# A hybrid attention layer on eight cores: w_in laid out slab by slab, eight row sums of the modulation ahead of token group 1, squares of group 3 added by GpSimd

## The chip, the cores and the metric

The kernel runs on the eight cores of one Trainium2 chip. Each core works on one element of the batch (8) with its own copy of the weights, and no core waits for another. The time is that of the slowest core, in microseconds of the device; lower is better. A core has five engines that run side by side, each with its own queue of instructions in order: TensorE (PE, matmuls), VectorE (DVE), ScalarE (ACT), GpSimd (POOL) and SyncE (SP), which issues most of the DMA transfers. They wait for each other with semaphores.

## The reference, cut to what matters

```python
mod = silu(c) @ w_ada + b_ada                       # w_ada: 2048 x 6144
shift, scale, gate = split(mod, 3)
h = rms_norm(x, g_norm) * (1 + scale) + shift       # x: 2048 tokens x 2048
proj = h @ w_in                                     # 2048 x 9296
qa, ka, va, za, q_idx, k_idx, w_idx, qb, kb, vb, zb = split(proj, COL_SPLITS)
# q, k: rms norm per head of 128; two groups of 8 heads
ya = dsa_attention(qa, ka, va, q_idx, k_idx, w_idx) # index scores pick 256 keys a query
yb = moba_attention(qb, kb, vb)                     # own block + 3 past blocks of 256
y = concat([ya * silu(za), yb * silu(zb)]) @ w_out
out = x + gate * y
```

The change lies in what comes first: the norm of x, the modulation (shift and scale), and the projection of q_idx, which needs the modulated x of all tokens.

## The kernel before, in words

**Token groups.** The tokens are worked on transposed, in four groups G of 512 tokens. `x_tile(G, dh)` is 128 features (dh, 0 to 15) of one group. Group 0 lies in the tile RI, group 1 in the upper half of hT, group 2 later in RP (once w_ada is through it), group 3 later in RI. The modulated result, bf16, goes to hT.

**The norm.** For groups 0 and 1 ScalarE squares pairs of tiles (line 730) and TensorE adds them up with a matrix of ones (line 1227). For groups 2 and 3 ScalarE squares (line 742) into two buffers in turn, VectorE adds the squares of all 16 tiles into two sums, `xsum` (`sum_squares`, line 986: 14 adds of 128x512 float32), and TensorE makes the total of those two (`total`, line 1235). ScalarE makes the root (lines 748 and 750), VectorE multiplies each tile by it (`normalize`, line 970).

**The modulation.** shift and scale are wanted with features on partitions. So w_ada's first 4096 columns come transposed, as 32 transfers `load_ada(n)` of 1 MB through four buffers `adaw`, which lie in RP. `column(n)` on VectorE (line 977) multiplies one by silu(c), broadcast over partitions, and sums along the row. Two of them, n = 2 dh and 2 dh + 1, and two small instructions (lines 1007 and 1008) give Shv and Avec for the features dh. `load_ada(n)` waits for `column(n - 4)`. With Avec and Shv, ScalarE modulates groups 0 and 1 (line 757); groups 2 and 3 are shared by ScalarE (even dh) and VectorE (odd dh, line 993).

**The projection of q_idx.** It has 32 parts, (s, G) with s = 0 to 7, a slab of 128 columns of w_in, and the group; each is 16 matmuls of 128x512 (line 1250). The first eight, s = 0 to 3 with groups 0 and 1, run side by side, one matmul each for every dh as soon as that dh is modulated. Then come s = 4 to 7 for groups 0 and 1 as wholes, with `total(2)` ahead of the last one; then group 2, with `total(3)` after its fifth part; then group 3. After that the keys and the weights of the index (slab 8), and at 304 us the long part, whose order is written out in a table by costs.

**Slabs of w_in.** SP loads a slab as float32 in two halves (`load(n)`, line 528) into the two halves of stg, GpSimd casts each to bf16 into its place (`cast(n)`, line 675), and `load(n + 1)` waits for the casts of slab n, half by half. The transfer takes 128 columns out of rows of 9296, so each contiguous piece is 512 B.

**The order that is written out** for the front: SP takes turns, slab q, group 1's quarter q, w_ada block q, for q = 0 to 3; then blocks 4 to 31, with slab 4 behind block 27; then slab 5 and group 2's quarters with slabs 6 and 7; group 3's quarters; slabs 8 and 9. VectorE: the 16 normalizes of group 0, then for each dh a normalize of group 1 and the two row sums, then four casts out of PSUM, then for groups 2 and 3 the sums, normalizes and modulations. GpSimd: slabs 0 to 9.

Of the kernel before, what the change touches and what calls it, by code (L numbers as in the profile page):

```python
# [11 lines left out]
ALU = mybir.AluOpType  # L12
# [255 lines left out]
def build_nc():  # L268
# [12 lines left out]
    bsc_d = dram("bsc", [128, 16])  # L281
    bgate_d = dram("bgate", [1, D])
    g2_d = dram("g2", [128, 16])
    win_d = dram("w_in", [D, DIN])
    gains_d = dram("gains", [128, 5])
    wout_d = dram("w_out", [D, D])
    pow2_d = dram("pow2", [128, 16])
# [6 lines left out]
    win_v = win_d.rearrange("(dh dl) n -> dl dh n", dl=128)  # L294
    wout_v = wout_d.rearrange("(mh ml) n -> ml mh n", ml=128)
    y_v = y_d.rearrange("a p t -> p a t")

# [5 lines left out]
    with es:  # L303
# [83 lines left out]
        gains = small[:, 368:373]  # L387
# [5 lines left out]
               for b in (382, 406)]  # L393
# [42 lines left out]
        v_out = Sem("v_out")  # L436
        v_gated = Sem("v_gated")
        p_const = Sem("p_const")
        p_cast = Sem("p_cast")
        p_top = Sem("p_top")  # L440
        p_wo = Sem("p_wo")
        sems = [d_const, d_c, d_cb, *d_ada, *d_x[0], *d_x[1], *d_w, *d_qs[0], *d_qs[1], *d_qi, *d_ys, *d_yr, *d_gada, d_gb, *d_wo[0], *d_wo[1], *d_xo, *d_out,
                t_mod, t_x, t_proj, t_ring, t_acc, t_pv, t_out, a_mod, a_x, a_proj, a_sq, a_ring, a_rs, a_score,
                v_mod, v_ada, v_x, v_norm, v_proj, v_dg, v_top, v_mask, v_gate, v_pm, v_y, v_out, v_gated, p_const, p_cast, p_top, p_wo]

        def slab(n):

            if n < 8:
                return 4096 + 128 * n, 128, [(slabs[n], 0, 128)]
            if n == 8:  # L450
                return 5120, 80, [(wki[:, :, 0:64], 0, 64), (wki[:, :, 64:128], 0, 64), (wwi, 64, 80)]
            p, i = divmod(n - 9, 4)
            u = UNITS[p]
            return QB[u // 8][i] + 128 * (u % 8), 128, [(W[i], 0, 128)]
# [66 lines left out]

        def sp(e):
            def load(n):
                c0, ncol, casts = slab(n)
                for hf in range(2):
                    if n:
                        e.wait_ge(*p_cast.at(n - 1, hf))
                    e.dma_start(out=stg[hf][:, :, 0:ncol], in_=win_v[:, 8 * hf:8 * hf + 8, c0:c0 + ncol]).then_inc(*d_w[hf].up(n))

            def load_x(G, q):  # L530
                dst = xhigh[:, 4 * q:4 * q + 4, :] if G == 1 else xrp[q // 2][:, 4 * (q % 2):4 * (q % 2) + 4, :] if G == 2 else xlow[:, 4 * q:4 * q + 4, :]
# [31 lines left out]

            load_x2(0)
            load_x2(1)
            load(6)
            load_x2(2)
            load(7)
            load_x2(3)
            for q in range(4):  # L570
                e.wait_ge(*a_x.at(0, 4 * q + 3))
                load_x(3, q)
# [91 lines left out]
        def pool(e):  # L664
            e.memset(onesf[:, :], 1.0).then_inc(*p_const.up("ones"))
            e.memset(epsc, EPS).then_inc(*p_const.up("eps"))

            def cast(n):
                c0, ncol, casts = slab(n)
                for free in slab_free(n):  # L670
                    e.wait_ge(*free)
                for hf in range(2):
                    e.wait_ge(*d_w[hf].at(n))
                    for dst, s0, s1 in casts:
                        e.tensor_copy(out=dst[:, 8 * hf:8 * hf + 8, :], in_=stg[hf][:, :, s0:s1]).then_inc(*p_cast.up(n, hf))  # L675

            e.memset(kiT_hi[0:64, :], 0.0).then_inc(*p_const.up("ki_hi"))
            e.wait_ge(*p_const.at("ki_hi"))
            e.memset(kiT[64:128, :], 0.0).then_inc(*p_const.up("ki"))
            e.wait_ge(*p_const.at("ki"))  # L680
            for n in range(10):
                cast(n)
            for dh in (14, 15):
                e.wait_ge(*(a_x, v_x)[dh % 2].at(2, dh))
            for par in range(2):
                e.memset(Vv[par][:, :, 128:129], 1.0).then_inc(*p_const.up("vones"))
            for dh in (14, 15):
                e.wait_ge(*(a_x, v_x)[dh % 2].at(3, dh))
            e.memset(mbt[:, 0:64], 0.0).then_inc(*p_const.up("mbt"))
            e.wait_ge(*p_const.at("mbt"))  # L690
            e.memset(past, NEG).then_inc(*p_const.up("neg"))
            e.wait_ge(*p_const.at("neg"))
            for n in range(1, 8):
                e.memset(past[:, 2 * n:2 * n + 2, 0:n], 0.0).then_inc(*p_const.up("past"))
            for n in range(10, 13):
                cast(n)
            for ph in range(17):
                for p, s in ORDER[ph]:
                    if s[0] == "W":
                        if p < 15:  # L700
                            cast(13 + 4 * p + s[1])
                    elif s[0] == "R":
                        for tb in (p - 1, 16 - p):
                            a, slot, c0 = block_of(tb)
                            e.wait_ge(*a_score.at(tb, tb // 4))
                            if tb >= 2:
                                e.wait_ge(*v_top.at("range", tb))
                            e.affine_select(out=a[:, tb * 128:(tb + 1) * 128], in_=a[:, tb * 128:(tb + 1) * 128], pattern=[[-1, 128]],
                                            compare_op=ALU.is_ge, fill=NEG, base=0, channel_multiplier=1).then_inc(*p_top.up(tb))
            for cc in range(16):  # L710
                e.wait_ge(*t_proj.at(15, CHUNK_MAJOR[cc // 4 * 4 + 3]))
                for hf in range(2):
                    e.wait_ge(*d_wo[cc % 2][hf].at(cc))
                    e.tensor_copy(out=wob[:, 8 * hf:8 * hf + 8, cc * 128:(cc + 1) * 128], in_=stgo[cc % 2][hf]).then_inc(*p_wo.up(cc, hf))


        def act(e):
# [6 lines left out]
            def square(G, d2):  # L724
                e.wait_ge(*d_x[G % 2][d2 // 2].at(G))
                if G < 2:
                    if G or d2 >= 2:
                        e.wait_ge(*t_x.at("sq", *((G, d2 - 2) if d2 >= 2 else (G - 1, d2 + 6))))
                    dst = xsq[d2 % 2].rearrange("p (a t) -> p a t", a=2)
                    e.activation(out=dst, in_=x_pair(G, d2), func=AF.Square).then_inc(*a_x.up("sq", G, d2))  # L730
                else:
                    if d2 == 0 and G == 2:
                        e.wait_ge(*t_x.at("sq", 1, 7))
                    elif d2 == 0:
                        e.wait_ge(*t_x.at("ss", 2))
# [230 lines left out]
        def dve(e):  # L966
# [250 lines left out]
        def pe(e):  # L1217
# [286 lines left out]
def _in_maps(inputs):  # L1504
# [11 lines left out]
                      np.asarray(inputs["k_norm_b"], np.float32)[0]], axis=1).astype(np.float32)  # L1516
    pow2, cbf, biasc = _consts()
    w_ada_t = np.ascontiguousarray(w_ada[:, 0:2 * D].T.reshape(2, 16, 128, D).transpose(1, 0, 2, 3)).reshape(32, 128, D)
    w_ada_g = np.ascontiguousarray(w_ada[:, 2 * D:3 * D])
    maps = []  # L1520
    for b in range(8):
# [22 lines left out]
```

## Time and profile before

| | us |
|---|---|
| median of 3 runs | 2083.57 |
| lowest and highest | 2083.08 and 2085.06 |
| the profiled execution, its own time | 2081.79 |
| its span on the slowest core (6) | 2080.2 |
| spans of the eight cores | 2072.5 to 2080.2 |
| busy: TensorE matmuls | 1896.1 (91%) |
| busy: VectorE | 1194.7 (57%) |
| busy: ScalarE | 1177.7 (57%) |
| busy: GpSimd | 203.2 (10%) |

The span runs from the first to the last instruction of a core; the time has about 2 us around it. All stretches given below are counted from the span's start on core 6. The page's slices of 52 us show TensorE at 6, 5, 5, 7 and 8 tenths in the first five and at 9 nearly throughout from the seventh on; the DMA engines are at 9, 7, 9 and 9 tenths in the first four and at 1 to 4 for most of the rest. An engine that is idle and not the bottleneck costs nothing.

### The profile page before, as it was taken

How to read it: one execution, taken by the hardware profiler on the slowest of the kernel's cores; microseconds unless marked ns; L12 is line 12 of the kernel's file. 1: busy time of each engine (PE TensorE's matmuls, PEld its weight loads, DVE VectorE, ACT ScalarE, POOL GpSimd, SP SyncE). 2: the span in 40 equal slices, each digit the busy share in tenths (PEclk: the TensorE clock that was granted, in tenths of full speed). 3: DMA queues.
4: the chain of work that ended last, by engine and by line, in shares of the span. 5: the costliest groups of instructions: out<-in, count | busy, mean ns of one | idle time of the engine just before them, and what ended most of it. 6: DMA issues, size and time to landing. Idle time of an engine off the chain costs nothing.

```text
span 2080.2 us, 54586 instructions; the slowest of 8 cores (2072.5 to 2080.2 us)
## 1 busy us (share of the span) xinstructions
PE 1896.1 (91%) x19252; PEld 1246.1 (60%) x19252; DVE 1194.7 (57%) x2423; ACT 1177.7 (57%) x2267; POOL 203.2 (10%) x217
## 2 busy tenths in 40 slices
PE   6557899999999989898999999999999999989999
PEld 2112345666665748475665767867867868755444
DVE  2584722464647476575747485766755645655443
ACT  3223528787877777777877665565665665631000
POOL 1001110100000000001000001011010111420000
PEclk9657999999999999999999999999999999999999
DMA  9799331212111111212111113343342122784554
GB/s 266 230 338 304 96 108 47 64 38 55 47 52 52 30 52 35 69 28 70 35 50 47 48 48 81 103 127 95 98 129 71 43 83 63 192 237 137 152 154 143
DMA packets 237994, 214.16 MB, mean 103 GB/s; under 512 B 10658, under 2 KB 203426, under 8 KB 232098
## 3 DMA queue, kind: packets, MB, share of 16 engines
q1 hardware_dynamic: 224292, 189.69, 32.3%
q10 hardware_dynamic: 13440, 20.98, 2.7%
q8 instruction: 164, 2.69, 0.5%
q14 instruction: 98, 0.80, 0.1%
HBM read 185.47 MB, written 25.17 MB: 101 GB/s over the span
## 4 chain that ended last, share of the span: by engine, by line
PE 70%; DVE 10%; issue 8%; DMA 6%; ACT 5%; SPq 1%; DVEq 0%; POOL 0%; ACTq 0%; POOLq 0%
PE ps L1350 19%; PE ps L1354 15%; PE ps L1331 10%; PE ps L1400 5%; PE ps L1375 5%; PE ps L1414 4%; PE ps L1250 3%; DMA RP<-w_ada_t 3%; PE ps L1378 2%; DVE M L1178 2%; PE ps L1427 2%; DMA stg<-w_in 1%; DVE bmT L977 1%; ACT P L863 1%; PE ps L1360 1%
## 5 line engine op out<-in xcount | busy, mean ns | idle before, releaser
L1354 PE MATMUL ps<-hT,W 128*128 128x512 bf16 x2048 | 514.5, 381 | 29.9 <-DVE RP L1100 23.4
L863 ACT ACTIVATE P<-ps,small 128x512 bf16<-128x512 f32 (+3 forms) x640 | 396.1, 623 | 239.9 <-PE ps L1375 156.8
L1350 PE MATMUL ps<-W,hT 128*128 128x128 bf16 x8192 | 529.5, 219 | 0.0
L1350 PEld LDWEIGHTS ps<-W,hT 128*128 128x128 bf16 x8192 | 477.5, 98 | 19.7 <-issue 11.0
L1354 PEld LDWEIGHTS ps<-hT,W 128*128 128x128 bf16 x2048 | 187.1, 98 | 213.6 <-issue 48.5
L1146 DVE TENSOR_TENSOR P<-P,mask 128x512 bf16<-128x512 bf16 (+1 forms) x320 | 208.7, 659 | 161.3 <-ACT P L863 159.5
L1178 DVE TENSOR_SCALAR_CACHE_REDUCE M<-RI,small 128x384 uint8<-128x384 f32 (+7 forms) x196 | 282.4, 1473 | 0.1
L675 POOL CAST W<-stg 128x1024 bf16<-128x1024 f32 x136 | 142.7, 1074 | 1360.9 <-PE ps L1350 672.5
L1375 PE MATMUL ps<-RP 128*128 128x128 bf16 x2176 | 258.6, 219 | 13.2 <-ACT EX L907 5.0
L1400 PE MATMUL ps<-RP,P 128*128 128x129 bf16 x2176 | 230.4, 220 | 18.8 <-DVE P L1146 9.2
L1375 PEld LDWEIGHTS ps<-RP 128*128 128x128 bf16 x2176 | 178.9, 98 | 68.9 <-issue 33.1
L1414 PE MATMUL ps<-RI 128*128 128x512 bf16 (+3 forms) x640 | 203.6, 348 | 17.7 <-ACT P L863 6.6
L1400 PEld LDWEIGHTS ps<-RP,P 128*128 128x128 bf16 x2176 | 156.8, 98 | 74.8 <-issue 36.3
L907 ACT ACTIVATE EX<-ps 128x512 bf16<-128x512 f32 (+3 forms) x320 | 166.4, 542 | 55.4 <-PE ps L1414 51.6
L1100 DVE SCALAR_TENSOR_TENSOR RP<-ps,small,sd 128x512 bf16<-128x512 f32 x128 | 95.7, 747 | 129.1 <-ACT sd L885 127.0
L1115 DVE TENSOR_TENSOR RP<-ps,sd 128x512 bf16<-128x512 f32 x64 | 44.2, 690 | 171.2 <-ACT sd L899 171.2
L1250 PE MATMUL ps<-hT,W 128*128 128x512 bf16 x256 | 83.0, 492 | 52.8 <-ACT hT L757 52.8
L1331 PE MATMUL ps<-hT,RI 128*128 128x512 bf16 x512 | 122.6, 383 | 1.5 <-DMA W<-y_s 1.5
L907 ACT ACTIVATE RI<-ps 128x512 bf16<-128x512 f32 (+3 forms) x200 | 102.0, 536 | 26.4 <-PE ps L1414 23.2
L874 ACT ACTIVATE sqt<-ps 128x512 bf16<-128x512 f32 x128 | 76.5, 598 | 54.3 <-PE ps L1354 41.4
L880 ACT ACTIVATE sd<-ps,small 128x512 f32<-128x512 f32 x128 | 87.7, 686 | 31.6 <-PE ps L1360 27.5
L1378 PE MATMUL ps<-bmT,cbf_s 128*128 128x128 bf16 x704 | 101.8, 219 | 0.0
(147 smaller groups left out, 2003.7 us busy)
## 6 DMA issues: line engine op xcount, KB each, us to landing
stg<-w_in SPq DMA_DIRECT2D x144, 512.0 KB, 5.0
RP<-w_ada_t SPq DMA_DIRECT2D x32, 1024.0 KB, 9.6
M<-w_ada_g SPq DMA_DIRECT2D x64, 256.0 KB, 3.2
bmT<-x SPq DMA_DIRECT2D x42, 256.0 KB, 3.7
out<-sd ACTq DMA_DIRECT2D x42, 256.0 KB, 3.9
RI<-xt SPq DMA_DIRECT2D x8, 1024.0 KB, 13.9
stg<-w_out SPq DMA_DIRECT2D x16, 512.0 KB, 5.9
M<-w_out SPq DMA_DIRECT2D x16, 512.0 KB, 6.9
```

Source lines behind the costliest of these rows:

```text
L863: e.activation(out=Pt[k % 4][:, 128 * b0:512], in_=PS[n % 3][:, 128 * b0:512], func=AF.Exp, bias=biasc[:, 16 * h + v:16 * h + v + 1], scal ...
L907: e.activation(out=rts[nl % 16][:, 0:cw], in_=PS[n % 3][:, 0:cw], func=AF.Relu).then_inc(*a_ring.up(n))
L1146: e.tensor_tensor(out=Pt[k % 4][:, 128 * b0:512], in0=Pt[k % 4][:, 128 * b0:512], in1=maskv[:, mo:mo + 128 * (4 - b0)], op=ALU.mult).then_ ...
L1178: e.tensor_scalar(out=junk[:, c0:c0 + 128 * (tb + 1)], in0=sa, scalar1=r["mid"], scalar2=None, op0=ALU.is_ge, op1=ALU.add, accum_out=r["cn ...
L1250: ins = e.matmul(out=PS[QI_BANK[n]], lhsT=slabs[s][:, dh, :], rhs=hT[:, dh, G * 512:(G + 1) * 512], start=(dh == 0), stop=(dh == 15))
L1331: ins = e.matmul(out=PS[3 + nt % 3], lhsT=y, rhs=wob[:, mh, dc * 512:(dc + 1) * 512], start=(mh == 0), stop=(mh == 15))
L1350: ins = e.matmul(out=bank[:, qh * 128:(qh + 1) * 128], lhsT=hT[:, dh, tb * 128:(tb + 1) * 128], rhs=W[r][:, dh, :], start=(dh == 0), stop= ...
L1354: ins = e.matmul(out=bank, lhsT=W[r][:, dh, :], rhs=hT[:, dh, i * 512:(i + 1) * 512], start=(dh == 0), stop=(dh == 15))
L1375: ins = e.matmul(out=region, lhsT=kT[a % 2][:, i * 128:(i + 1) * 128], rhs=qT[a % 2][:, tb * 128:(tb + 1) * 128], start=True, stop=not pas ...
L1378: ins = e.matmul(out=region, lhsT=ident_bf[:, 8 * tb + i // 2:8 * tb + i // 2 + 1].to_broadcast([128, 128]), rhs=bmT[a % 2], start=False, ...
L1400: ins = e.matmul(out=o_half[b // 2][:, b % 2, 0:129], lhsT=Pt[k % 4][:, b * 128:(b + 1) * 128], rhs=Vv[a % 2][:, 4 * j + b - v, 0:129], st ...
L1414: e.matmul(out=bank[:, 0:cw], lhsT=qi[slot][:, col:col + 128], rhs=(kiT, kiT_hi)[hg % 2][:, ch * 512:ch * 512 + cw], start=True, stop=True ...
```

## The change

**w_in is laid out slab by slab** on the host: `w_in_s` holds 72 slabs of 128 partitions x 2048 numbers, in which a half slab is one piece of 4 KB for each partition; the 80 columns of the index's keys and weights go to `w_in_i`. `slab(n)` no longer gives a column offset.

**Eight row sums go first.** VectorE does `columns(dh)` for dh = 0 to 3 ahead of the first normalize of group 1, and from there after each normalize(1, dh) the row sums of dh + 4. Normalizes 12 to 15 stand at the end, without row sums.

**The squares of group 3 are added by GpSimd** (`tensor_tensor` with the new semaphore `p_x`), behind the cast of slab 7 and ahead of that of slab 8. VectorE adds those of group 2 alone.

**On SP** group 2's third quarter is loaded ahead of slab 6 and its last ahead of slab 7, instead of behind them.

```diff
-win_d = dram("w_in", [D, DIN])
+wsl_d = dram("w_in_s", [72, 128, D])
+widx_d = dram("w_in_i", [128, 16, 80])
...
 def load(n):
-    c0, ncol, casts = slab(n)
+    ncol, casts = slab(n)
+    src = widx_d if n == 8 else wsl_d[n - (n > 8), :, :].rearrange("p (a n) -> p a n", a=16)
...
-        e.dma_start(out=stg[hf][:, :, 0:ncol], in_=win_v[:, 8 * hf:8 * hf + 8, c0:c0 + ncol]).then_inc(*d_w[hf].up(n))
+        e.dma_start(out=stg[hf][:, :, 0:ncol], in_=src[:, 8 * hf:8 * hf + 8, :]).then_inc(*d_w[hf].up(n))
...
 load_x2(0)
 load_x2(1)
+load_x2(2)
 load(6)
-load_x2(2)
+load_x2(3)
 load(7)
-load_x2(3)
...
-for n in range(10):
+for n in range(8):
+    cast(n)
+for d2 in range(1, 8):
+    e.wait_ge(*a_x.at("sq", 3, d2))
+    for h in range(2):
+        if d2 > 1:
+            e.wait_ge(*p_x.at("sum", 3, d2 - 1, h))
+        e.tensor_tensor(out=xsum[h], in0=xsum[h], in1=xsq[d2 % 2][:, 512 * h:512 * (h + 1)], op=ALU.add).then_inc(*p_x.up("sum", 3, d2, h))
+for n in range(8, 10):
     cast(n)
...
-for dh in range(16):
-    normalize(1, dh)
+def columns(dh):
     column(2 * dh)
     column(2 * dh + 1)
...
+for dh in range(4):
+    columns(dh)
+for dh in range(16):
+    normalize(1, dh)
+    if dh < 12:
+        columns(dh + 4)
...
+sum_squares()
 for G in (2, 3):
-    sum_squares(G)
     for dh in range(16):
         normalize(G, dh)
```

The rows of VectorE's queue behind the normalizes of group 0 (RI is group 0, hT group 1, RP a block of w_ada), before:

```order
L970 TENSOR_TENSOR RI<-RI,sd 128x512 x16
L970 TENSOR_TENSOR hT<-hT,sd 128x512
L977 SCALAR_TENSOR_TENSOR bmT,small<-RP,mask 128x2048 x2
L1007 TENSOR_TENSOR small<-small 128x1
L1008 TENSOR_SCALAR small<-small 128x1
L970 TENSOR_TENSOR hT<-hT,sd 128x512
```

And in the changed kernel:

```order
L978 TENSOR_TENSOR RI<-RI,sd 128x512 x16
L985 SCALAR_TENSOR_TENSOR bmT,small<-RP,mask 128x2048 x2
L1013 TENSOR_TENSOR small<-small 128x1
L1014 TENSOR_SCALAR small<-small 128x1
L985 SCALAR_TENSOR_TENSOR bmT,small<-RP,mask 128x2048 x2
```

The first row sums stand right behind group 0, four pairs of them, and only then the first normalize into hT. The end of the same loop, up to the casts of the first projections (P and M from PSUM), in the changed kernel:

```order
L978 TENSOR_TENSOR hT<-hT,sd 128x512
L985 SCALAR_TENSOR_TENSOR bmT,small<-RP,mask 128x2048 x2
L1013 TENSOR_TENSOR small<-small 128x1
L1014 TENSOR_SCALAR small<-small 128x1
L978 TENSOR_TENSOR hT<-hT,sd 128x512 x4
L1026 CAST P<-ps 128x16x32 x2
```

Four normalizes of group 1 now stand behind the last row sum, where there was none. GpSimd's queue around the adds (sqt and yt are the two sums, mask holds the squares, the casts into M and bmT are slab 8), as a piece of the difference:

```order
 L675 CAST EX<-stg 128x1024 x4
 L675 CAST mask<-stg 128x1024 x4
+L688 TENSOR_TENSOR sqt<-sqt,mask 128x512
+L688 TENSOR_TENSOR yt<-yt,mask 128x512
+L688 TENSOR_TENSOR sqt<-sqt,mask 128x512
```

The new rows, 14 in all, stand between the cast of slab 7 and that of slab 8.

## Rows read from the trace of the kernel before

**Rows 1.** Stages: start and end, length, busy time of each engine, DMA share
```profile
core 6: us, PE busy (x) PEld busy (x) DVE busy (x) ACT busy (x) POOL busy (x), PEclk, DMA share, GB/s
20.00:54.00 34.00, 21.26 (x43) 8.68 (x43) 11.35 (x17) 13.79 (x14) 6.28 (x6) 0.88 0.98 282
62.80:77.00 14.20, 6.70 (x8) 2.52 (x8) 4.77 (x4) 3.13 (x4) 0.00 (x0) 0.63 0.06 12
90.00:140.00 50.00, 28.13 (x67) 8.35 (x68) 45.56 (x58) 13.46 (x18) 0.00 (x0) 0.57 1.00 344
```

**Rows 2.** Chain of waits: start, duration, what (row sum or transfer)
```profile
50.75 11.72 DMA hT<-xt
...
98.34 2.31 DVE bmT L977 x2
...
147.49 2.31 DVE bmT L977 x2
...
155.72 14.12 DMA RP<-w_ada_t
```

**Rows 3.** VectorE's timeline: start, duration, line, operation, idle time before it
```profile
33.62 11.18 DVE L970 TENSOR_TENSOR RI<-RI,sd 128x512 f32<-128x512 f32 x16 [12.69 <-ACT sd L750]
72.13 0.69 DVE L970 TENSOR_TENSOR hT<-hT,sd 128x512 f32<-128x512 f32 x1 [27.34 <-ACT sd L750]
...
77.80 0.68 DVE L970 TENSOR_TENSOR hT<-hT,sd 128x512 f32<-128x512 f32 x1
...
83.46 0.68 DVE L970 TENSOR_TENSOR hT<-hT,sd 128x512 f32<-128x512 f32 x1
...
173.12 0.26 DVE L1008 TENSOR_SCALAR small<-small 128x1 f32<-128x1 f32 x1
```

**Rows 4.** TensorE's timeline
```profile
174.50 3.57 PE L1250 MATMUL ps<-hT,W 128*128 128x512 bf16 x8 [2.93 <-ACT hT L757]
177.86 14.62 PE L1250 MATMUL ps<-hT,EX 128*128 128x512 bf16 x64
...
236.86 2.05 PE L1235 MATMUL ps<-sqt,onesf 128*128 128x512 f32 x2 [7.06 <-DVE yt L986]
...
278.49 3.62 PE L1299 MATMUL ps<-hT,M 128*128 128x512 bf16 x16
```

**Rows 5.** ScalarE's timeline, the last two modulations of groups 0 and 1
```profile
173.54 0.81 ACT L757 ACTIVATE hT<-RI,small 128x512 bf16<-128x512 f32 x1 [4.99 <-DVE small L1008]
174.26 0.80 ACT L757 ACTIVATE hT<-hT,small 128x512 bf16<-128x512 f32 x1
```

**Rows 6.** SP's timeline, the issue of block 0
```profile
19.86 0.79 SPq L538 DMA_DIRECT2D RP<-w_ada_t  x1
```

**Rows 7.** VectorE's timeline, the adds of group 3's squares
```profile
226.06 0.69 DVE L986 TENSOR_TENSOR sqt<-sqt,mask 128x512 f32<-128x512 f32 x1 [2.56 <-ACT mask L742]
...
227.28 1.10 DVE L986 TENSOR_TENSOR sqt<-sqt,mask 128x512 f32<-128x512 f32 x1
...
236.03 0.68 DVE L986 TENSOR_TENSOR yt<-yt,mask 128x512 f32<-128x512 f32 x1
```

**Rows 8.** DMA of 100:140, 600:700, 1990:2040 (packets, MB, share), then landing in 20:54
```profile
q1 hardware_dynamic: 1898, 13.82, 99.9%
...
q1 hardware_dynamic: 8016, 4.65, 16.7%
...
q1 hardware_dynamic: 2094, 3.80, 30.8%
...
RP<-w_ada_t SPq DMA_DIRECT2D x4, 1024.0 KB, 11.3
```

**Rows 9.** Groups of GpSimd: count, busy time, mean ns, idle time before them
```profile
L675 POOL CAST W<-stg 128x1024 bf16<-128x1024 f32 x136 | 142.7, 1074 | 1360.9 <-PE ps L1350 672.5 <-PE ps L1354 592.6 <-DMA stg<-w_in 59.2
...
L708 POOL TENSOR_SCALAR_AFFINE_SELECT RI<-RI 128x128 f32<-128x128 f32 x16 | 4.7, 294 | 61.6 <-DVE small L1061 58.2 <-DVE small L1063 3.4
```

**Rows 10.** GpSimd's timeline, the last cast of slab 8
```profile
231.52 0.75 POOL L675 CAST bmT<-stg 128x128 bf16<-128x128 f32 x1
```

More of the change, by code:

```diff
@@ L292, in build_nc @@
     y_d = dram("y_s", [8, 128, L], BF16, kind="Internal")
-    win_v = win_d.rearrange("(dh dl) n -> dl dh n", dl=128)
     wout_v = wout_d.rearrange("(mh ml) n -> ml mh n", ml=128)
@@ L438, in build_nc @@
         p_const = Sem("p_const")
+        p_x = Sem("p_x")
         p_cast = Sem("p_cast")
@@ L443, in build_nc @@
                 t_mod, t_x, t_proj, t_ring, t_acc, t_pv, t_out, a_mod, a_x, a_proj, a_sq, a_ring, a_rs, a_score,
-                v_mod, v_ada, v_x, v_norm, v_proj, v_dg, v_top, v_mask, v_gate, v_pm, v_y, v_out, v_gated, p_const, p_cast, p_top, p_wo]
+                v_mod, v_ada, v_x, v_norm, v_proj, v_dg, v_top, v_mask, v_gate, v_pm, v_y, v_out, v_gated, p_const, p_x, p_cast, p_top, p_wo]
         def slab(n):
             if n < 8:
-                return 4096 + 128 * n, 128, [(slabs[n], 0, 128)]
+                return 128, [(slabs[n], 0, 128)]
             if n == 8:
[L451 to L454, printed above, removed]
+                return 80, [(wki[:, :, 0:64], 0, 64), (wki[:, :, 64:128], 0, 64), (wwi, 64, 80)]
+            return 128, [(W[(n - 9) % 4], 0, 128)]
         def slab_free(n):
@@ L668, in cast @@
             def cast(n):
-                c0, ncol, casts = slab(n)
+                ncol, casts = slab(n)
                 for free in slab_free(n):
@@ L736, in square @@
                     elif d2 >= 3:
-                        e.wait_ge(*v_x.at("sum", G, d2 - 2))
+                        e.wait_ge(*(v_x if G == 2 else p_x).at("sum", G, d2 - 2, 1))
                     elif d2 == 1 and G == 3:
-                        e.wait_ge(*v_x.at("sum", 2, 7))
+                        e.wait_ge(*v_x.at("sum", 2, 7, 1))
                     for h in range(2):
@@ L978, in column, with sum_squares @@
                                        accum_out=(shraw, scraw)[w][:, dh:dh + 1]).then_inc(*v_ada.up(n))
-            def sum_squares(G):
+            def sum_squares():
                 for d2 in range(1, 8):
-                    e.wait_ge(*a_x.at("sq", G, d2))
+                    e.wait_ge(*a_x.at("sq", 2, d2))
                     for h in range(2):
                         if d2 > 1:
-                            e.wait_ge(*v_x.at("sum%d" % h, G, d2 - 1))
-                        e.tensor_tensor(out=xsum[h], in0=xsum[h], in1=xsq[d2 % 2][:, 512 * h:512 * (h + 1)], op=ALU.add).then_inc(*v_x.up("sum%d" % h, G, d2))
-                        v_x.value["sum", G, d2] = v_x.count
+                            e.wait_ge(*v_x.at("sum", 2, d2 - 1, h))
+                        e.tensor_tensor(out=xsum[h], in0=xsum[h], in1=xsq[d2 % 2][:, 512 * h:512 * (h + 1)], op=ALU.add).then_inc(*v_x.up("sum", 2, d2, h))
             def modulate(G, dh):
@@ L1232, in total @@
                 e.wait_ge(*evacuated(8 * G - 8))
-                e.wait_ge(*v_x.at("sum", G, 7))
+                e.wait_ge(*(v_x if G == 2 else p_x).at("sum", G, 7, 1))
                 for h in range(2):
@@ L1518, in _in_maps @@
     w_ada_t = np.ascontiguousarray(w_ada[:, 0:2 * D].T.reshape(2, 16, 128, D).transpose(1, 0, 2, 3)).reshape(32, 128, D)
+    rows = w_in.reshape(16, 128, DIN)
+    starts = [4096 + 128 * n for n in range(8)] + [QB[u // 8][i] + 128 * (u % 8) for u in UNITS for i in range(4)]
+    w_in_s = np.stack([np.ascontiguousarray(rows[:, :, c0:c0 + 128].transpose(1, 0, 2)).reshape(128, D) for c0 in starts])
+    w_in_i = np.ascontiguousarray(rows[:, :, 5120:5200].transpose(1, 0, 2))
     w_ada_g = np.ascontiguousarray(w_ada[:, 2 * D:3 * D])
@@ L1526, in _in_maps @@
             "bsh": lay(b_ada[0:D]), "bsc": lay(b_ada[D:2 * D]), "bgate": np.ascontiguousarray(b_ada[2 * D:3 * D][None, :]),
-            "g2": lay(g_norm), "w_in": w_in, "gains": np.ascontiguousarray(gains), "w_out": w_out,
+            "g2": lay(g_norm), "w_in_s": w_in_s, "w_in_i": w_in_i, "gains": np.ascontiguousarray(gains), "w_out": w_out,
             "pow2": pow2, "cbf": cbf, "biasc": biasc,
```

## The prediction

> **What bounds the kernel now.** I read the stages first, then the chain of waits, then each engine's timeline. From 304 us on TensorE has work almost without a break, and the order of that part is not changed: whatever the front part gains or loses is passed on one for one. I call a 1 MB piece of w_ada a block (0 to 31) and one of w_in a slab.
>
> The front has three places that the change touches. **First, the stream of the modulation.** The blocks come through four buffers, and a buffer is free only after a row sum on VectorE (line 977). VectorE stands idle from 44.8 us to 72.13 us, because its next instruction in order is normalize(1, 0), which waits for the root of token group 1 [rows 3]. Four blocks are asked for by then and no fifth can be: between 62.8 and 77 us the DMA engines are busy 6% of the time [rows 1]. From 90 to 140 us they run at 344 GB/s, share 1.00, and VectorE waits for blocks instead: row sum 9 starts at 98.34 us, row sum 25 at 147.49 [rows 2], so a block takes 49.15 / 16 = 3.07 us, while an undisturbed round of VectorE (a normalize, two row sums, two small ones) takes 83.46 - 77.80 = 5.66 us, less than two blocks, 6.14 [rows 3]. The chain of waits is a string of w_ada transfers up to 155.72 + 14.12 = 169.8 us [rows 2]. I call T the moment the last column of A is ready, 173.38 us [rows 3]; the last 8 of the first matmuls then run to 177.86, T + 4.5 [rows 4]. **Second and third, the totals** of the squares of groups 2 and 3: before the latter TensorE idles 7.06 us until VectorE's last add, which ends at 236.7 us [rows 4, 7].
>
> **Part 1: row sums ahead of group 1.** Nothing is added; 8 row sums move from behind normalize(1, 0) into VectorE's idle time. After normalize(0, 15) at 44.8 us, row sum 0 takes 2.31 us [rows 2, 3], and SP asks for block 4 at 47.2 us instead of 75. The queue then still holds the last x and w_in transfers, so it never empties: the stream is set by bytes alone up to block 31. From row sum 3 on each waits for its block. The first use of group 1 is pushed behind row sum 7, to about 76 us, which costs nothing, since T doesn't hang on it in the new order: VectorE's own work behind row sum 7 is 12 x 5.66 = 67.9 us and would be done near 144 us; the stream is later and stays the bound.
>
> Now the stream. Before, its first part (x of groups 0 and 1, four slabs, four blocks) ends at 50.75 + 11.72 = 62.5 us [rows 2]. **Part 2, the w_in layout,** turns pieces of 512 B into pieces of 4 KB. Stretches of nearly one size give 13.82 MB in 99.9% of 40 us for 8 KB pieces (1,898 packets, 7.3 KB on average), 346 GB/s; 4.65 MB in 16.7% of 100 us for 512 B (8,016 packets, 580 B), 278 GB/s; 3.80 MB in 30.8% of 50 us for 2 KB pieces of x, 247 GB/s [rows 8]. A slab of 1.05 MB costs 3.77 us now. Pieces of 4 KB are not in the trace; I bound them by the last and the first, 4.25 and 3.03 us, and take the middle rate, 297 GB/s, as their size lies between: 3.53 us, a gain of 0.24 us a slab, 1.0 for four (from 1.9 lost to 3.0 won). The DMA share from 20 to 54 us is 0.98 [rows 1]; with fewer pieces to issue the holes may close: 0.7 us (0 to 1.3). So the first part ends at 62.5 - 1.0 - 0.7 = 60.8 us. Then come 28 blocks at 3.07, 86.0 us, and one slab among them, 3.5: block 31 lands at 150.3 us instead of 169.8. **Gain 19.5 us** (15.1 to 22.6). The later slabs gain nothing: GpSimd's casts into W wait for TensorE in 672.5 + 592.6 of the 1,360.9 us they wait, and for the transfers in 59.2, at the start [rows 9].
>
> The Trainium skill, "DMA: Bandwidth & Descriptors", Specifications, puts the smallest transfer that still runs at line rate at 512 B. By that the layout gives nothing, since 512 B meets it; the rows of this case disagree, 278 against 346 GB/s. What it would make of the time is rival (c).
>
> **The price at the end of the stream.** The new loop does normalize(1, dh) and then the row sums of dh + 4, so at T four normalizes of group 1 (12 to 15) are still to come. ScalarE has seven modulations left, 0.72 us apart [rows 5], and TensorE 28 matmuls where it had 8. The first starts after a normalize (0.68), a modulation (0.81) and the hand-overs, T + 1.7 [rows 3, 5]. The first 8 go at 0.446 us each as before, 3.57 us, the other 20 at 14.62 / 64 = 0.228 us, 4.6 us: half the duration is the higher of the two clock levels, which TensorE had by 177.9 us, once it worked without holes [rows 4]. The stage ends at T + 9.8 instead of T + 4.5. **Loss 5.3 us**; with the high level throughout ScalarE's last modulation sets T + 7.0, a loss of 2.5; at the low one throughout (28 x 0.446), 9.7.
>
> **Part 3: squares of group 3 on GpSimd.** What starts these adds is ScalarE, whose squares of group 3 stand behind its modulations of group 2; the first add can start no earlier than now, 226.06 us on the old time scale [rows 7]. VectorE was idle then, so taking the adds off it frees nothing on the path. Its 14 adds end at 236.7 us, some 1.8 us of it lost to the casts of slab 8 beside them (1.10 us instead of 0.69) [rows 7, 10]. GpSimd shows no add of two tensors. Nearest rows: a cast that reads the same 4 KB a partition takes 1.07 us, half of it 0.54, if one operand alone counts; the affine select of 128 columns takes 0.294, four of them 1.18 [rows 9]. I take 1.1 us, by the bytes read: 14 x 1.1 = 15.4 us, ending at 241.5. **Loss 4.8 us** at the second total, where TensorE's idle time grows from 7.1 to 11.9 us. Lower end: as fast as undisturbed VectorE, paced by ScalarE's squares, a gain of 1.8; upper end 14 x (1.18 + 0.1 for a hand-over), a loss of 7.3. The Trainium skill, "GPSIMD Engine Reference", 3.1 Elementwise, has an fp32 add of 2,048 columns at 4,497 ns there against 2,293 on VectorE and advises against it; a quarter, 1.12 us (an estimate from that page), would make the loss 5.0, and it speaks against this part of the change.
>
> Behind the adds in GpSimd's queue stand the casts of slabs 8 and 9. Slab 8 was cast by 232.3 us [rows 10] and will be near 246 on the old scale, while TensorE reads it from 278.5 us [rows 4]; SP's load of slab 9 waits for that cast, and what follows it on SP waits for group 3's modulation in any case. If that cover were gone it would cost the excess alone. On SP, x2(2) and x2(3) pass ahead of slabs 6 and 7, which costs nothing: slab 7 should be cast near 173 us, and TensorE, out of the first 8 projections at T + 9.8 = 164, needs it six projections of 3.5 us later, near 185; the squares of group 2 are paced by those projections through ScalarE's queue, not by the x transfers.
>
> **The sum**, on the profiled execution (span 2080.2 us, its own time 2081.8, the median of the runs shown 2083.6): -19.5 + 5.3 + 4.8 = **-9.4 us**, so 2083.6 - 9.4 = **2074.2 us**. With all ends together: -22.6 + 2.5 - 1.8 = -21.9, and -15.1 + 9.7 + 7.3 = +1.9.
>
> **Rivals.** (a) *GpSimd hides in ScalarE's pace*: adds of 0.6 us or less. Then -19.5 + 5.3 - 1.8 = -16.0, 2067.6 us. For it: a one-input cast goes at 1 ns a column [rows 9]. Against it: the second operand. 0.13. (b) *Part 1 doesn't do what it says*: the hole in the stream stays in part, because block 0 lands only with the others near 60 us, sharing the engines with them; block 4 then comes some 5 us late: -4.4, 2079.2 us. Against it: block 0 is asked for at 19.86 us [rows 6], and the four blocks take 11.3 us at the median to land [rows 8]. 0.08. (c) *The layout gives 0*, as by the page's rule of 512 B: each slab still 3.77 us, so the first part ends at 61.8 and block 31 lands at 61.8 + 86.0 + 3.8 = 151.6 us, a gain of 18.2 and in sum -8.1, 2075.5 us. 0.12. (d) *The other side, slower*: an add on GpSimd carries a fixed cost, as the cast of only 128 columns, 0.75 us, hints [rows 10]. At 0.75 + 1.07 = 1.82 us the chain of adds takes 25.5 us instead of 10.7, a loss of 14.8: -19.5 + 5.3 + 14.8 = +0.6, 2084.2 us; at 2.1 us an add, +4.5, 2088.1 us. It decides from 1.78 us an add. Against it: the cast of 1,024 columns takes 1.07 with its fixed cost in it. 0.07.
>
> **How the numbers follow.** The forecast has 0.60, the rivals 0.13, 0.08, 0.12 and 0.07. The range of 8 in 10 leaves out only the corners in which several ends meet: 2063 to 2083. About 0.2%, 4.2 us, is what a measurement of this kernel can tell from no change. Faster by more: nearly all of the forecast, (a) and (c), half of (b): 0.84. Within: 0.11. Slower by more: half of (d) and the corner of low clock and slow pieces: 0.05.
>
> **What would show it.** Right: DMA share near 1 from 20 to 150 us; the last row sum near 150; 28 matmuls of the first projections behind T; an idle time of 12 us before the second total, put down to GpSimd; from there on the same profile, moved forward by 9 to 10 us. Wrong: a DMA hole behind 60 us (b), adds well off 1.1 us (a, d), slabs not faster than 3.77 us (c), or TensorE waiting for a cast of slabs 5 to 8, which I hold to be covered.

## The result and the profile after

The changed kernel takes **0.9978 of the time before, 95% interval 0.9968 to 0.9987**: 4.6 us less, 2.7 to 6.7, on 2083.6 us. The forecast was 9.4 us less, 0.9955. The ratio compares undisturbed runs; the plain median of all 14 runs of the changed kernel, 2093.39 us, has disturbed ones in it and can't be set beside 2083.57. The profiled execution took 2080.49 us; its slowest core, core 4, has a span of 2078.9 us, the eight cores 2064.0 to 2078.9.

The row of TensorE and that of the DMA engines in the page's 40 slices, after:

```profile
PE   7458799999998989898989999999999999989999
...
DMA  8997231201111111102111113333332113684444
```

The second DMA slice (52 to 104 us), in which the hole of before lay, rose from 7 to 9 tenths; the fourth fell from 9 to 7, since the stream ends earlier. From the sixth slice on TensorE is full as before. The stages of core 4, cut finer than in [rows 1] (start and end, length, busy time of each engine, TensorE's clock, DMA share, GB/s):

```profile
core 4: us, PE busy (x) PEld busy (x) DVE busy (x) ACT busy (x) POOL busy (x), PEclk, DMA share, GB/s
20.00:44.00 24.00, 20.12 (x41) 8.33 (x39) 10.83 (x17) 11.89 (x12) 5.79 (x5) 0.86 1.00 331
44.00:54.00 10.00, 6.63 (x9) 2.52 (x8) 8.77 (x9) 2.00 (x2) 6.99 (x3) 0.66 0.68 204
54.00:64.00 10.00, 2.80 (x5) 1.18 (x5) 0.63 (x1) 2.00 (x2) 1.66 (x2) 0.64 1.00 339
64.00:90.00 26.00, 11.79 (x25) 3.76 (x24) 21.24 (x27) 5.06 (x7) 0.00 (x0) 0.63 0.98 327
90.00:140.00 50.00, 27.09 (x64) 7.98 (x64) 43.76 (x57) 12.15 (x16) 0.00 (x0) 0.57 1.00 337
```

The hole of before (6% between 62.8 and 77 us) is gone. A new, smaller one stands at 44 to 54 us: share 0.68. What happens there is seen on three engines. VectorE (start, duration, line, operation, idle time before it), and behind it its last two row sums:

```profile
33.34 11.08 DVE L978 TENSOR_TENSOR RI<-RI,sd 128x512 f32<-128x512 f32 x16 [11.07 <-ACT sd L758]
44.35 2.28 DVE L985 SCALAR_TENSOR_TENSOR bmT<-RP,mask 128x2048 bf16<-128x2048 f32 x1
...
46.74 2.93 DVE L985 SCALAR_TENSOR_TENSOR bmT<-RP,mask 128x2048 bf16<-128x2048 f32 x1
...
49.78 0.80 DVE L1013 TENSOR_TENSOR small<-small 128x1 f32<-128x1 f32 x1
...
63.37 2.29 DVE L985 SCALAR_TENSOR_TENSOR bmT<-RP,mask 128x2048 bf16<-128x2048 f32 x1 [10.39 <-DMA RP<-w_ada_t]
...
153.56 2.29 DVE L985 SCALAR_TENSOR_TENSOR bmT<-RP,mask 128x2048 bf16<-128x2048 f32 x1 [0.58 <-DMA RP<-w_ada_t]
...
156.68 0.26 DVE L1014 TENSOR_SCALAR small<-small 128x1 f32<-128x1 f32 x1
156.87 3.21 DVE L978 TENSOR_TENSOR hT<-hT,sd 128x512 f32<-128x512 f32 x4
```

GpSimd: the casts of slab 2, and the first and the last of the 14 adds:

```profile
42.48 8.09 POOL L675 CAST W<-stg 128x1024 bf16<-128x1024 f32 x2 [7.02 <-DMA stg<-w_in_s]
...
215.19 1.27 POOL L688 TENSOR_TENSOR sqt<-sqt,mask 128x512 f32<-128x512 f32 x1 [35.64 <-ACT mask L750]
...
231.08 1.27 POOL L688 TENSOR_TENSOR yt<-yt,mask 128x512 f32<-128x512 f32 x1
```

SP, the loads of slab 3, of the last quarter of group 1 and of the blocks behind it:

```profile
47.60 3.37 SPq L528 DMA_DIRECT2D stg<-w_in_s  x2
51.02 0.43 SPq L533 DMA_DIRECT2D hT<-xt  x1
```

Before, the same two casts stood in VectorE's pause, behind its last normalize, and took 1.04 us each (core 6):

```profile
44.72 1.04 POOL L675 CAST W<-stg 128x1024 bf16<-128x1024 f32 x1 [8.89 <-DMA stg<-w_in]
46.46 1.04 POOL L675 CAST W<-stg 128x1024 bf16<-128x1024 f32 x1 [0.70 <-DMA stg<-w_in]
```

Now they take 8.09 us together (5.4 to 8.2 on the eight cores). VectorE's normalizes and row sums lie over them, and slab 3, with all that stands behind it on SP, waits for them. Row sum 0 starts right behind group 0, as meant; row sum 3 gets its block at 63.4 us, row sum 31 at 153.56 (170.0 on core 6 before, 168.1 at the median of the cores). T is 156.68 + 0.26 = 156.9 us.

TensorE: the matmuls behind T, and the second total (line 1248; before it [rows 4] had 7.06 us idle, put down to VectorE):

```profile
159.71 7.44 PE L1263 MATMUL ps<-hT,W 128*128 128x512 bf16 x27 [4.32 <-ACT hT L765]
166.99 13.98 PE L1263 MATMUL ps<-hT,EX 128*128 128x512 bf16 x63
...
232.49 2.04 PE L1248 MATMUL ps<-sqt,onesf 128*128 128x512 f32 x2 [14.24 <-POOL yt L688]
```

The cores differ by several us among themselves, in the front and behind it: in the profile after, the long part takes from 1770.1 to 1778.6 us, depending on the core, with the same instructions in it. A whole run tells a change of 3 us badly. So beside each ratio I give the front, as the median over the eight cores of the profiled execution: when row sum 31 starts, when the stage of the first eight projections ends, when the second total starts, TensorE's idle time before it, and when the long part starts. Differences in the text are made of unrounded values.

| kernel | row sum 31 | stage ends | second total | idle before it | long part | ratio of the time |
|---|---|---|---|---|---|---|
| before | 168.1 | 175.5 | 234.5 | 7.4 | 302.0 | 1 |
| changed | 153.8 | 166.6 | 232.0 | 14.2 | 299.3 | 0.9978 (0.9968 to 0.9987) |
| a_part3_undone | 154.6 | 166.7 | 225.6 | 7.6 | 292.3 | 0.9954 (0.992 to 0.9988) |
| b_part3_alone | 167.3 | 175.2 | 240.7 | 13.8 | 307.7 | 1.0013 (0.9984 to 1.0042) |
| c_layout_alone | 163.1 | 170.6 | 229.6 | 7.2 | 296.5 | 0.9961 (0.9918 to 1.0003) |
| h_rowsums_alone | 155.9 | 169.2 | 227.8 | 7.7 | 295.0 | 0.995 (0.9935 to 0.9965) |
| d_wait_cast | 150.8 | 163.5 | 227.9 | 14.3 | 295.9 | 0.9976 (0.9943 to 1.0009) |
| f_norms_early | 154.5 | 162.1 | 226.9 | 14.2 | 294.2 | 0.9945 (0.993 to 0.996) |
| i_two | 154.6 | 162.3 | 220.2 | 7.6 | 287.7 | 0.9911 (0.9897 to 0.9924) |
| g_all_three | 150.6 | 158.7 | 216.5 | 7.4 | 284.2 | 0.991 (0.9894 to 0.9927) |

### The profile page after: what moved, and what is told of

The parts are those of the page before. It is cut to its first block, busy times and chain, and to the rows that moved or that the text cites. A ratio compares the mean times of both kernels' runs of the same rounds, so it can differ in the third digit from the quotient of the medians.

```text
span 2078.9 us, 54367 instructions; the slowest of 8 cores (2064.0 to 2078.9 us)
## 1 busy us (share of the span) xinstructions
PE 1879.7 (90%) x19033; PEld 1247.4 (60%) x19252; DVE 1186.0 (57%) x2409; ACT 1176.0 (57%) x2267; POOL 224.6 (11%) x231
## 4 chain that ended last, share of the span: by engine, by line
PE 70%; DVE 9%; issue 9%; DMA 7%; ACT 4%; POOL 1%; SPq 0%; DVEq 0%; ACTq 0%; another core or an unknown queue 0%; POOLq 0%
PE ps L1363 19%; PE ps L1367 15%; PE ps L1344 10%; PE ps L1413 6%; PE ps L1388 5%; DMA RP<-w_ada_t 4%; PE ps L1427 3%; PE ps L1263 3%; PE ps L1391 2%; DVE M L1191 2%; PE ps L1440 2%; DMA stg<-w_in_s 1%; ACT P L871 1%; PE ps L1373 1%; DVE RP L1113 1%
## 5 line engine op out<-in xcount | busy, mean ns | idle before, releaser
L1367 PE MATMUL ps<-hT,W 128*128 128x512 bf16 x1960 | 498.6, 381 | 32.9 <-DVE RP L1113 25.2
L675 POOL CAST W<-stg 128x1024 bf16<-128x1024 f32 x136 | 148.3, 1116 | 1345.1 <-PE ps L1363 674.2
L1388 PE MATMUL ps<-RP 128*128 128x128 bf16 x2176 | 257.9, 219 | 15.3 <-ACT EX L915 5.0
L1427 PE MATMUL ps<-RI 128*128 128x512 bf16 (+3 forms) x556 | 173.9, 343 | 18.1 <-ACT P L871 6.1
L1263 PE MATMUL ps<-hT,W 128*128 128x512 bf16 x251 | 78.7, 478 | 49.5 <-ACT hT L765 49.2
```

What stands on the lines that cost most here:

```text
L1367: ins = e.matmul(out=bank, lhsT=W[r][:, dh, :], rhs=hT[:, dh, i * 512:(i + 1) * 512], start=(dh == 0), stop=(dh == 15))
L1388: ins = e.matmul(out=region, lhsT=kT[a % 2][:, i * 128:(i + 1) * 128], rhs=qT[a % 2][:, tb * 128:(tb + 1) * 128], start=True, stop=not pas ...
L1427: e.matmul(out=bank[:, 0:cw], lhsT=qi[slot][:, col:col + 128], rhs=(kiT, kiT_hi)[hg % 2][:, ch * 512:ch * 512 + cw], start=True, stop=True ...
```

## Experiments

### a_part3_undone: the squares of group 3 back on VectorE

```diff
-for n in range(8):
-    cast(n)
-for d2 in range(1, 8):
-    e.wait_ge(*a_x.at("sq", 3, d2))
...
-for n in range(8, 10):
+for n in range(10):
     cast(n)
...
-sum_squares()
 for G in (2, 3):
+    sum_squares(G)
```

> The changed kernel with part 3 undone: VectorE adds the squares of group 3 again. Theory: a chain of 14 adds of 1.22 us on GpSimd costs 17.2 us where VectorE's costs 10.7, and TensorE's idle time ahead of the second total grew from 7.1 to 14.2 us; undone, that idle time is back near 7 us and the time is 6.5 to 7.2 us below the changed kernel, about 11.5 us below the kernel before (ratio 0.9945). Rival: the idle time is ScalarE's pace in squaring, and moving the adds back changes nothing (ratio 0.9978).

Measured: 0.9954, with an interval that overlaps the changed kernel's, so the whole time alone doesn't tell the two apart; at the front, the long part starts at 292.3 instead of 299.3 us, 7.0 us earlier. The idle time before the second total is again VectorE's, here on core 3:

```profile
228.66 2.04 PE L1240 MATMUL ps<-sqt,onesf 128*128 128x512 f32 x2 [7.28 <-DVE yt L986]
```

What follows: part 3 costs the changed kernel 7.0 us of the front, nearly all of it in that one idle time (14.2 against 7.6).

### b_part3_alone: only the adds on GpSimd, on the kernel before

```diff
-for n in range(10):
+for n in range(8):
+    cast(n)
+for d2 in range(1, 8):
+    e.wait_ge(*a_x.at("sq", 3, d2))
...
+for n in range(8, 10):
     cast(n)
```

> The kernel before with part 3 alone: the squares of group 3 added by GpSimd, old layout, old order of row sums. Theory: a pure loss of 6.5 to 7.2 us, ratio 1.0033, with an idle time of 14 us ahead of the second total. Rival: the loss was special to the shifted front part (slabs and adds closer together), and here it is 2 us or less (ratio 1.001).

Measured: 1.0013, whose interval excludes neither no change nor the expected 1.0033; at the front + 5.7 us, idle time 13.8 instead of 7.4 (core 0):

```profile
241.04 2.05 PE L1245 MATMUL ps<-sqt,onesf 128*128 128x512 f32 x2 [14.28 <-POOL yt L688]
```

From both sides part 3 is a loss, 5.7 and 7.0 us of the front.

### c_layout_alone: only the slabs' layout, on the kernel before

```diff
-win_d = dram("w_in", [D, DIN])
+wsl_d = dram("w_in_s", [72, 128, D])
+widx_d = dram("w_in_i", [128, 16, 80])
...
-        e.dma_start(out=stg[hf][:, :, 0:ncol], in_=win_v[:, 8 * hf:8 * hf + 8, c0:c0 + ncol]).then_inc(*d_w[hf].up(n))
+        e.dma_start(out=stg[hf][:, :, 0:ncol], in_=src[:, 8 * hf:8 * hf + 8, :]).then_inc(*d_w[hf].up(n))
```

> The kernel before with the w_in layout alone. Theory: pieces of 4 KB move at 330 to 340 GB/s, as the changed kernel's first stretch shows, so each of the first four slabs takes some 0.65 us less and slab 4 as well; the root of group 1 and the last row of A come 3 us earlier, ratio 0.9985. Rival: 512 B is already enough for line rate, and the time doesn't move (ratio 1.000).

Measured: 0.9961, with an interval that just reaches 1; row sum 31 starts 5.0 us earlier, the long part 5.5. The layout alone brings more than I gave it. In its trace the first normalize of group 1 starts at 65.5 us at the median of the cores, before at 69.8, and the hole lies some 4 us earlier. It is hardly shorter: added up over stretches of 1 us with a share below one half, the DMA engines are idle for 11.6 us at the median, before for 12.0. Core 3, which has one of the two shortest holes (8.7 us):

```profile
63.61 0.69 DVE L970 TENSOR_TENSOR hT<-hT,sd 128x512 f32<-128x512 f32 x1 [18.59 <-ACT sd L750]
```

```profile
54.00:64.00 10.00, 4.17 (x10) 1.44 (x8) 0.39 (x1) 3.32 (x4) 1.04 (x1) 1.00 0.43 166
```

### h_rowsums_alone: only the row sums ahead of group 1

The changed kernel with w_in in its old layout and the squares of group 3 on VectorE; the row sums' order and SP's are the changed kernel's.

```diff
-src = widx_d if n == 8 else wsl_d[n - (n > 8), :, :].rearrange("p (a n) -> p a n", a=16)
...
+win_v = win_d.rearrange("(dh dl) n -> dl dh n", dl=128)
...
-for n in range(8, 10):
+for n in range(10):
     cast(n)
```

> Part 1 alone: eight row sums ahead of group 1, with w_in in its old layout (pieces of 512 B) and VectorE adding the squares of group 3. By the prediction: the stream is set by bytes alone, row sum 31 starts at 168.1 - 17.8 + some 3 us of the starved casts, near 153.5; tail + 5.3. By what the other runs add up to (layout alone moved row sum 31 by 5.0 us, both together by 13.5 to 14.3): row sum 31 near 159, the long part starts near 297, ratio about 0.9975. A third case, part 1 nearly worthless on its own (the hole stays): row sum 31 later than 163, ratio 1.00 or above, since the tail of 5 us is still paid.

Measured: 0.995; row sum 31 at 155.9, between my two numbers; the long part at 295.0 us, 7.0 earlier than before and 2.0 earlier than I expected by adding up. Its casts of slab 2 are starved too (core 1), but the DMA engines don't run dry:

```profile
44.37 6.22 POOL L675 CAST W<-stg 128x1024 bf16<-128x1024 f32 x2 [7.08 <-DMA stg<-w_in]
```

```profile
44.00:54.00 10.00, 2.78 (x5) 1.17 (x4) 7.26 (x8) 2.00 (x2) 6.22 (x2) 0.72 1.00 292
54.00:64.00 10.00, 4.13 (x7) 1.41 (x6) 1.62 (x2) 2.00 (x2) 2.08 (x2) 0.84 0.99 301
```

With a, c and the kernel before this makes a square of parts 1 and 2, in the start of the long part: neither 302.0, layout 296.5, row sums 295.0, both 292.3. (What is called row sums here includes the order of the loads on SP.) The layout is worth 5.5 us alone and 2.8 on top of the row sums; the row sums are worth 7.0 alone and 4.3 on top. The two don't add up, by 2.7 us. They don't share the hole of before, since the layout alone hardly shortens it. With both, the queue is worked off so fast that the starved casts open a new hole (share 0.59 to 0.69 from 44 to 54 us on the cores of a), which h doesn't have (0.95 to 1.00). Closing that hole is worth 3.3 us (d, against the changed kernel) or 3.5 us (g against i), about what is missing.

### d_wait_cast: the first row sum waits for the cast of slab 2

```diff
+e.wait_ge(*p_cast.at(2, 1))
 for dh in range(4):
     columns(dh)
```

> The changed kernel with one wait more: VectorE's row sum 0 waits until GpSimd has cast slab 2. Theory: in the changed kernel the early row sums, which read two float32 operands, hold up GpSimd's casts of slab 2 (8.1 us for two instead of 2.1), slab 3 is asked for 5 to 6 us late, and the DMA engines run at a share of 0.68 from 44 to 54 us, a hole of 3.2 us. With the wait the casts take 1.04 us each, the hole closes, block 31 lands 2.5 to 3 us earlier (row sum 31 starts near 150.5 on the slowest core instead of 153.6), and the time is some 3 us below the changed kernel (ratio 0.9964). Rival: the hole comes from the order of the queue or the landing of slab 2, and a further wait leaves it or makes it worse (ratio 0.9978 or above).

Measured: 0.9976, as the changed kernel, with an interval too wide to see 3 us. The mechanism is plain in the trace (core 6): GpSimd's two casts take 3.29 us, SP asks for slab 3 at 46.33 us instead of 47.60 and is done with it in 1.31 us instead of 3.37, and the share of 44 to 54 us is 0.98. Over the eight cores the pair of casts takes 2.7 to 4.5 us, the share is 0.87 to 1.02 (changed: 0.62 to 0.90), and group 1's last quarter is asked for at 47.4 us at the median instead of 51.0.

```profile
43.95 3.29 POOL L675 CAST W<-stg 128x1024 bf16<-128x1024 f32 x2 [6.96 <-DMA stg<-w_in_s]
```

```profile
46.33 1.31 SPq L528 DMA_DIRECT2D stg<-w_in_s  x2
```

```profile
44.00:54.00 10.00, 4.43 (x6) 2.02 (x7) 7.72 (x10) 2.00 (x2) 3.25 (x3) 0.66 0.98 300
```

Row sum 31 starts 3.0 us earlier at the median, though row sum 0 starts 3 us later. The long part starts 3.3 us earlier; that median holds two cores, 6 and 7, that fell behind only after the second total (304.9 and 305.8 us), and by the other six it is 4.5. That the whole kernel gains by it isn't shown.

### f_norms_early: normalizes 12 to 15 spread over the loop

```diff
-for dh in range(16):
+for dh in range(12):
     normalize(1, dh)
-    if dh < 12:
-        columns(dh + 4)
+    if dh % 3 == 2:
+        normalize(1, 12 + dh // 3)
+    columns(dh + 4)
```

> The changed kernel with one more edit: normalizes 12 to 15 of group 1 no longer stand behind the last row sum, but one each behind normalizes 2, 5, 8 and 11. My theory: the tail at the end of the stream (28 matmuls and 7 modulations behind T, the stage of the first eight projections ending at T + 9.9 in the median of the cores) is there only because of these four; the first eight now end near T + 4.5 as in the kernel before, and the start of the long part moves from 299.2 us (median of the cores of the changed kernel) to about 294.5; ratio about 0.9955. Rival: four rounds of VectorE grow from 5.7 to 6.4 us, over two blocks (6.14), and the stream waits for buffers: T slips by up to 1 us and half of the gain is left. Second rival: the tail is covered by something else (the casts out of PSUM, slabs 5 to 8), and the second total stays where it was: start of the long part within 1 us of the changed kernel.

Measured: 0.9945; row sum 31 starts 0.7 us later at the median (154.5 against 153.8), less than the cores differ by, the stage of the first eight ends 7.6 us behind its start instead of 12.8 (7.4 before), and the long part starts 5.1 us earlier. On core 0 the stage ends at 162.01 us. VectorE has T there at 158.2 us, so that is T + 3.8:

```profile
152.72 9.45 PE L1264 MATMUL ps<-hT,W 128*128 128x512 bf16 x35 [4.86 <-ACT hT L765]
162.01 13.98 PE L1264 MATMUL ps<-hT,EX 128*128 128x512 bf16 x63
```

The first rival, that half of the gain is lost in longer rounds, falls: a slip of up to 0.7 us stands against 5.1 won. So does the second.

### g_all_three and i_two: the three edits together, with and without the wait

g is the changed kernel with the edits of a, d and f; i has those of a and f.

```diff
-e.wait_ge(*p_cast.at(2, 1))
 for dh in range(4):
     columns(dh)
```

> The changed kernel with three edits together: VectorE adds the squares of group 3 again (GpSimd casts slabs only), the first row sum waits for GpSimd's cast of slab 2, and normalizes 12 to 15 of group 1 go early. My theory: the three are independent and add up on the front: 299.2 (changed kernel) - 7.0 (squares) - 3.0 (hole in the stream closed) - 4.7 (tail) = 284.5 us for the start of the long part, 17.5 us earlier than the kernel before (302.0), ratio about 0.9918. Rival: the wait's 3 us don't arrive, since VectorE starts its row sums later by it: 287.5 us. Second rival: something else becomes late behind the earlier first projections (a slab's cast, the squares of group 2), which would show as a new idle time of TensorE between 160 and 230 us.

> The same as g_all_three without the wait for the cast of slab 2. My theory: the starved casts hold slab 3 back by 3 us as in the changed kernel, the DMA engines are busy about 0.7 of 44 to 54 us, and the long part starts 3 us later than in g_all_three, near 287.5 us; ratio about 0.9932. The rival (the wait costs what it wins): no difference between the two.

Measured: g 0.991, i 0.9911; long part at 284.2 and 287.7 us, against 284.5 and 287.5 expected. Row sum 31 starts 4.0 us earlier in g. No new wait of TensorE shows up. In g row sum 3 has its block at 60.94 us (core 6), in the changed kernel at 63.37 (core 4):

```profile
60.94 2.29 DVE L977 SCALAR_TENSOR_TENSOR bmT<-RP,mask 128x2048 bf16<-128x2048 f32 x1 [5.53 <-DMA RP<-w_ada_t]
```

Between g and i the run time shows no difference, though the front shows 3.5 us; the noise of the long part is of that size, so the worth of the wait in the whole stays open. Both beat the kernel before by 0.9% (g 0.73 to 1.06%), and their intervals lie wholly below the changed kernel's.

## Why the prediction was right and wrong

**Its frame held in the main.** What the front gains or loses is passed on, but "one for one" is not shown: in h, f and i the time fell by 10.4, 11.5 and 18.5 us and the front by 7.0, 7.8 and 14.3, each time below the ratio's interval. Why is open. (The front is read from one execution each.) The measured 4.6 us lies within the recorded range, on its side of faster, but it is barely half of the forecast. By the front (medians), row sum 31 gains 14.3, the tail takes back 5.3, the way from there to the second total 6.5 (its idle time grew by 6.8), and 0.3 us are won behind that total: 14.3 - 5.3 - 6.5 + 0.3 = 2.8 us, where the prediction had 19.5 - 5.3 - 4.8 = 9.4. Two terms were mis-sized. (The ratio's 4.6 us and the front's 2.8 differ by less than the ratio's interval is wide.)

**The stream: 19.5 predicted, 14.3 measured.** The step that failed is "The queue then still holds the last x and w_in transfers, so it never empties". It emptied: share 0.68 from 44 to 54 us. The reason is a resource that the prediction didn't look at. VectorE's idle time, into which the row sums moved, was also the time in which GpSimd cast slab 2: before, VectorE ended its normalizes at 44.8 us and the cast came then. Now the row sums follow on without a gap and the casts wait. Both engines lose time by each other, GpSimd far more: row sum 1, started at 46.74 us, takes 2.93 instead of 2.28 us and the small sum at 49.78 takes 0.80 instead of some 0.16, each some 0.65 longer, and the second ends at 50.58, where the pair of casts ends too (42.48 + 8.09 = 50.57). SP can't ask for slab 3 before its half of stg is free, and group 1's last quarter and block 3 stand behind that load. For the same reason "SP asks for block 4 at 47.2 us" was wrong in itself: block 4 stands behind all of these on SP, whose issues of blocks begin again at 51.50 us (core 4; 48.17 in d, core 6). d and g show the cause by taking it away: row sum 31 at 150.8 and 150.6, 3.0 (d against changed) and 4.0 us (g against i) earlier. The Trainium skill, "SBUF — State Buffer", Who interferes with whom, says that a VectorE instruction with two inputs from SBUF contends with a GpSimd instruction that reads SBUF, over ports that they share by an exclusive lock. Normalizes and row sums have two such inputs, and the trace agrees with contention: 8.09 us for two casts of 1.04. The casts of slab 2 stood in VectorE's gap in the trace before, at 44.72 and 46.46 us, and could have been seen there.

The rest of that term comes from the core on which I read it. I took the end of the stream from the slowest core, 6, whose row sum 31 started at 170.0 us; the median of the cores was 168.1. On the median the prediction comes to 19.5 - 1.9 = 17.6 us, and d, with the hole closed, gains 168.1 - 150.8 = 17.3. So with the casts out of the way the byte count comes out, but partly by luck, since two of its terms were off in opposite directions. A block takes 3.11 us ((153.56 - 63.37 - 3.2) / 28 with slab 4 at 3.2) instead of 3.07, 1.0 us in all; and a slab is cheaper than I said.

**Part 2, the slab: 3.53 us predicted.** Its own stretch, 550 to 650 us of the changed kernel, where about four fifths of the bytes are slabs in pieces of 4 KB and the rest comes in smaller ones (packets, MB, share):

```profile
q1 hardware_dynamic: 1861, 5.07, 15.3%
```

5.07 MB in 15.3 us are 331 GB/s, near the upper bound, not the middle rate: by that a slab takes 1.05 / 0.331 = 3.17 us (an estimate from this mixed stretch) instead of 3.77. Rival (c), that pieces of 512 B run as fast as longer ones, falls: c alone moved row sum 31 by 5.0 us. The rule behind it, that a transfer of 512 B is enough for line rate, is the Trainium skill's ("DMA: Bandwidth & Descriptors", Specifications). These traces disagree: the stretch that is mostly pieces of 512 B runs at 278 GB/s, the one that is mostly pieces of 4 KB at 331. That 5.0 us is more than four slabs at 0.6 us and the holes at 0.7 give (3.1), and on top of part 1 the layout moves row sum 31 by only 1.3 us (h against a) to 2.1 (h against the changed kernel), with the new hole in it; the prediction's 1.0 + 0.7 + 0.2 = 1.9 was for that case.

**The tail: 5.3 predicted, 5.3 measured** (stage end less row sum 31: 12.8 against 7.4). On core 4 the stage ends at 166.99 - 156.94 = T + 10.05, predicted T + 9.8, and 27 recorded matmuls in one run stand behind T. The sum hit, in part by luck, since its pieces miss by about 1 us each in opposite directions: the first of these matmuls starts at 159.71 us, T + 2.8 instead of T + 1.7, and they take 7.3 us instead of 8.2. TensorE was granted the lower of its two clock levels (0.50) up to 162.2 us and the higher (1.00) from 162.7 us, so the lower one held for 2.5 to 3.0 us of them, where the prediction had 3.57. f takes the cause away and the tail with it.

**Part 3: 4.8 predicted, 6.8 measured.** Mechanism, place and sign were right. The size of the add was not (the prediction took 1.1 us, "by the bytes read"): one starts every 1.22 us ((231.08 - 215.19) / 13) instead of 1.1, so 14 of them take 17.1 us, not 15.4, and start when ScalarE's first squares are there. The affine select, 1.18 us for four, was the better row than the bytes read. The Trainium skill, "GPSIMD Engine Reference", 3.1 Elementwise, gave 1.12 (an estimate from its figure); the trace has 9% to 13% more (1.22 to 1.27). Rival (d), from 1.78 us an add, and rival (a), 0.6 or less, fall.

**Rival (b)'s number, 2079.2 us, is what came out, but not by its mechanism.** No block came late because it shared the engines at 20 us; the hole came from casts 25 us later. The price of its hole (5.0 us) is above that of the real one (3.0 to 4.0); the chance of 0.08 was for one cause of a hole only.

**The casts of slabs 5 to 8, "covered"**: nothing late appeared there; TensorE's idle time before the second total ends on the adds, and the long part starts 67.3 us behind that total, as before (67.5).

## What to carry to other kernels

Before work is moved into an engine's idle time, look at who works in that gap on the engines beside it, not only at who waits for the gap to end: here two GpSimd casts lived in VectorE's pause, and the loads of a whole stream stood behind them. Count what stands behind the last item of a software pipeline; four normalizes left over cost 5 us, and spreading them over rounds that have slack cost at most 0.7. Two gains need not add up: here faster loads and earlier row sums together emptied a queue that neither of them alone had emptied at that place. And an engine that is "free" may still be the slower one on a chain that decides: undoing one of the three parts won 7 us of the front.

## What the runs showed of the hardware that I had not expected

- Two casts of 128x1024 float32 on GpSimd, 1.04 us each when VectorE is idle (1,074 ns is the mean of one in [rows 9]), took 2.3 to 4.7 us together over the end of VectorE's normalizes (all cores of c, d and g) and 5.4 to 8.8 us when row sums followed them without a gap (all cores of the changed kernel, a, f, h and i). On core 4 of the changed kernel, two of VectorE's instructions beside them took some 0.65 us longer each.
- SP's own time for issuing. The loads of slab 1 and of a quarter of x behind it hold SP for 4.37 and 3.30 us in h (core 1), with slabs in pieces of 512 B:

```profile
23.36 4.37 SPq L528 DMA_DIRECT2D stg<-w_in  x2
27.77 3.30 SPq L533 DMA_DIRECT2D hT<-xt  x1
```

and for 1.62 and 0.43 us in the changed kernel (core 4), with pieces of 4 KB:

```profile
24.04 1.62 SPq L528 DMA_DIRECT2D stg<-w_in_s  x2
25.71 0.43 SPq L533 DMA_DIRECT2D hT<-xt  x1
```

The quarter of x has the same pieces in both, so its 3.30 us come from what stands ahead of it in the queue. That this is why the layout alone is worth 5.0 us and not 3.1 fits, but is argued and wasn't tried.
